# Dealing the compression's first product to four 32-column quarters of the matrix array

## The edit

The 32 products of each of keys and values are dealt to four accumulators instead of one. The products of the weight chunk `c` (0 to 3, eight products each) are written to partitions 32c to 32c+15 of the bank, and so use columns 32c to 32c+15 of the array. The loops are swapped, so that consecutive products go to different quarters. ScalarE makes four copies of 16x512 instead of one (three of them into the new tile `hcs`), and VectorE adds the four before the GELU. The number of products, their sizes and the loads of `w1` stay as they were.

```diff
--- before.py
+++ after.py
@@ -269,6 +269,8 @@
         rbias = small2[:, 64:128]
         IDY = small2[:, 0:64]
 
+
+        hcs = at(11008, 3 * 512).rearrange("p (c f) -> p c f", c=3)
         w2 = hct
         pe_raw = at(45056, 256).rearrange("p (w l) -> p w l", w=2)
         lq = at(45312, 256).rearrange("p (w d) -> p w d", w=4)
@@ -823,7 +825,9 @@
                 first_evac(n)
 
             act.wait_ge(hc_done, 1)
-            act.activation(hcx[0:16, :], bank[4][0:16, :], ACT.Copy).then_inc(hc_copied, 1)
+            for c in range(4):
+                act.activation(hcx[0:16, :] if c == 0 else hcs[0:16, c - 1, :], bank[4][32 * c:32 * c + 16, :],
+                               ACT.Copy).then_inc(hc_copied, 1)
             first_evac(COMPRESS)
             act.wait_ge(hc_cubic, 1)
             act.activation(hcu[0:16, :], hcu[0:16, :], ACT.Tanh, scale=math.sqrt(2 / math.pi)).then_inc(hc_tanh, 1)
@@ -1080,7 +1084,9 @@
                                   ALU.add).then_inc(pe_added, 1)
             split_lower(4)
 
-            dve.wait_ge(hc_copied, 1)
+            for c in range(1, 4):
+                dve.wait_ge(hc_copied, c + 1)
+                link(dve.tensor_tensor(hcx[0:16, :], hcx[0:16, :], hcs[0:16, c - 1, :], ALU.add))
             link(dve.tensor_tensor(hcu[0:16, :], hcx[0:16, :], hcx[0:16, :], ALU.mult))
             link(dve.tensor_scalar(hcu[0:16, :], hcu[0:16, :], 0.044715, 1.0, ALU.mult, ALU.add))
             dve.tensor_tensor(hcu[0:16, :], hcu[0:16, :], hcx[0:16, :], ALU.mult).then_inc(hc_cubic, 1)
@@ -1601,11 +1607,11 @@
             for w in range(2):
                 pe.wait_ge(pe_added, w + 1)
                 pe.wait_ge(w1_in[w], 16 * NW1)
-                for c in range(NW1):
-                    for a in range(ND):
-                        la = c * ND + a
-                        last = mm(bank[4][0:16, 256 * w:256 * w + 256], KV[:, w, la, :], w1_chunk(w, c)[:, a, :],
-                                  start=(la == 0), stop=(la == NW1 * ND - 1))
+
+                for a in range(ND):
+                    for c in range(NW1):
+                        last = mm(bank[4][32 * c:32 * c + 16, 256 * w:256 * w + 256], KV[:, w, c * ND + a, :],
+                                  w1_chunk(w, c)[:, a, :], start=(a == 0), stop=(a == ND - 1))
             last.then_inc(hc_done, 1)
             for n in range(COMPRESS, len(FIRST) - 1):
                 group(G0 + n, FIRST[n])
```

## The program it belongs to

```python
NSA_KV, NSA_BLOCK, HEAD_DIM, NSA_CMP_HIDDEN = 2, 64, 64, 256      # SEQ = 512, so NB = 8

def compress(kv, pe, w1, w2):
    kb = kv.reshape(B, NB, NSA_BLOCK, HKV, dh) + pe[None, None, :, None, :]
    kb = kb.transpose(0, 1, 3, 2, 4).reshape(B, NB, HKV, NSA_BLOCK * dh)
    return jax.nn.gelu(kb @ w1) @ w2

kc = compress(k_cmp, pe_k, w1_k, w2_k)
vc = compress(v_cmp, pe_v, w1_v, w2_v)
```

## Where the time went without the edit

| | |
|---|---|
| time, median of 3 | 1498.86 us (1498.26 to 1503.97) |
| profiled execution: time / span | 1504.23 / 1502.5 us |
| mean granted TensorE clock | 0.977 of full |
| busy: TensorE, weight loads, VectorE, ScalarE, GpSimd | 94%, 65%, 59%, 45%, 21% |

### One profiled run, no edit

One profiled execution on the slowest core, in us unless ns is written; L12 is line 12 of the kernel. 1 busy time (PEld: TensorE's weight loads), 2 busy tenths in 40 slices (PEclk: granted clock), 3 DMA queues, 4 the chain that ended last, 5 costly groups with the idle time before them and its releaser, 6 DMA issues. The chain is left out here.

```text
span 1502.5 us, 18793 instructions
## 1 busy us (share of the span) xinstructions
PE 1416.3 (94%) x6452; PEld 984.0 (65%) x6452; DVE 890.9 (59%) x1670; ACT 680.8 (45%) x1040; POOL 319.2 (21%) x200
## 2 busy tenths in 40 slices
PE   7999999999997998999989999999999999999955
PEld 5577777667775587844457777666766766766622
DVE  3123555545564476368856766766766766666428
ACT  3234445545555351120046566556566565565300
POOL 1000000000000000000014434434434434434153
PEclk9999999999999999799999999999999999999978
DMA  9411211213203636422259999999999999999366
GB/s 307 151 57 57 84 57 58 84 50 119 85 29 72 209 112 218 143 110 109 88 190 333 363 366 361 350 359 359 356 362 355 351 354 351 351 357 340 139 255 260
DMA packets 103983, 327.14 MB, mean 218 GB/s; under 512 B 15792, under 2 KB 55280, under 8 KB 79344
## 3 DMA queue, kind: packets, MB, share of 16 engines
q1 hardware_dynamic: 79568, 269.37, 50.4%
q0 software_dynamic: 22848, 56.66, 10.4%
q10 hardware_dynamic: 1504, 0.30, 0.1%
HBM read 313.69 MB, written 37.75 MB: 234 GB/s over the span
## 5 line engine op out<-in xcount | busy, mean ns | idle before, releaser
L1302 DVE TENSOR_TENSOR halves<-floats,halves 128x4096 fp32r<-128x4096 f32 x64 | 283.2, 4425 | 152.5 <-ACT halves L952 152.5
L697 POOL DMA_INDIRECT y_rows<-floats,small x64 | 202.8, 3169 | 377.6 <-ACT floats L986 358.3
L1931 PE MATMUL bank<-floats,floats 128*128 128x512 f32 x512 | 233.8, 599 | 6.7 <-issue 2.3
L1907 PE MATMUL bank<-halves,halves 128*128 128x512 f32 x512 | 231.9, 453 | 3.1 <-DVE halves L1404 1.7
L952 ACT ACTIVATE halves<-floats 128x4096 fp32r<-128x4096 f32 x64 | 231.7, 3621 | 0.0
L1568 PE MATMUL bank<-halves,halves 128*128 128x512 f32 (+3 forms) x552 | 206.2, 374 | 4.0 <-DVE halves L1059 1.7
L1909 PE MATMUL bank<-halves,halves 128*128 128x512 f32 x512 | 202.0, 394 | 0.0
L1570 PE MATMUL bank<-halves,halves 128*128 128x512 f32 (+3 forms) x552 | 201.7, 365 | 0.0
L1569 PE MATMUL bank<-halves,halves 128*128 128x512 f32 (+3 forms) x552 | 201.3, 365 | 0.0
L1908 PE MATMUL bank<-halves,halves 128*128 128x512 f32 x512 | 199.6, 390 | 0.0
L1931 PEld LDWEIGHTS bank<-floats,floats 128*128 128x128 f32 x512 | 92.2, 190 | 104.2 <-issue 97.6
(11 more groups left out here) (253 smaller groups left out, 1937.2 us busy)
## 6 DMA issues: line engine op xcount, KB each, us to landing
floats<-in_exp_w_gate_dram SPq DMA_DIRECT2D x64, 1024.0 KB, 7.9
floats<-in_exp_w_up_dram SPq DMA_DIRECT2D x64, 1024.0 KB, 16.1
floats<-in_exp_w_down_dram SPq DMA_DIRECT2D x64, 1024.0 KB, 16.6
floats<-in_w_in_dram SPq DMA_DIRECT2D x24, 1024.0 KB, 5.5
floats<-in_nsa_w_k_dram SPq DMA_DIRECT2D x4, 1024.0 KB, 13.5
floats<-in_nsa_w_v_dram SPq DMA_DIRECT2D x4, 1024.0 KB, 9.9
gate_rows<-floats POOLq DMA_DIRECT2D x16, 256.0 KB, 3.6
floats<-gate_rows SPq DMA_DIRECT2D x4, 1024.0 KB, 24.2
```

The lines of the kernel that those rows point to most:

```text
L697: pool.indirect_dma_start(y_dram, bass.IndirectOffsetOnAxis(ap=idyr[0:CAP, r:r + 1], axis=0), y[0:CAP, r % 2, :], None, bounds_check=last_ ...
L1302: dve.tensor_tensor(gu_lower(r), gu_raw(r), gu_upper(r), ALU.subtract).then_inc(e_lower, 1)
L1907: mm(dst, xgh[:, r % 2, k, :], wh[:, :, k, :], start=(k == 0), stop=False)
L1931: last = mm(bank[5 + half][:, :], hT[:, r % 2, k, :], dn[:, k, 512 * half:512 * half + 512], start=(k == 0), stop=(k == NF - 1))
```

## Timing with the edit

New time over old: 0.9846, so faster.

The changed kernel took 1483.18 us (median of 4, 1471.28 to 1484.94) against 1501.41 us (median of 4, 1498.26 to 1506.21) of the kernel before: a ratio of 0.9846, with a 95% interval of 0.9802 to 0.989. It is faster by 1.1 to 2.0%. The profiled execution has a span of 1480.2 us against 1502.5 us before.

A forecast was written before the change was run, and what follows sets the result against it. TensorE was taken to bound this stretch, by streaming columns. The product falling from 27.8 to 8.5 us saves 19.3 us, additions hidden: 1498.9 - 19.3, about 1479.5 us; predicted 1480 us, between 1475 and 1488, chance 0.93 for faster.

The forecast's parts named there:

- The pace of one stream: Compression's first product: 128 matmuls 217 ns apart fill 27.8 us, paced by streaming 256 columns into one place, not by loads.
- The data are there: Weight chunk sent after the compression's last weights has landed by 52.66 us, so the product's earlier second half finds its data.
- Two streams seen, four forecast: First product: four column groups stream side by side as two do in attention jobs, about 54 ns an instruction, 7 us.
- imperfect filling: First product: 1 to 2 us added to the 7 us, giving 8.5 us instead of 27.8 us, 19.3 us less.
- The weaker form: First product: only two streams run at a time, 13.9 us remain and the time is 1485 us; no separate chance given.
- The hidden additions: Before the GELU: three copies and three adds, 3.8 us, hidden in 12.8 us between GELU's result and TensorE's need of it.
- The strongest way to the other side: First product: each column group change waits for the previous instruction's end, 48.5 us, total 1519.6 us; slower overall had chance 0.02.
- should simply start earlier: Stages after the product follow one another and start earlier; no further gain or loss was put in the sum.

The follow-up runs named there:

- the second set: The changed kernel unaltered, run once more beside the kernel before on one chip: 1481.47 us against 1502.76 us, ratio 0.9869.

## Afterwards

### Why the prediction was right

**The main cause.** The change takes 20.7 us from TensorE's path. The 128 matmul instructions of the compression's first product last 7.10 us together and not 27.80 us, since four streams of them run at once, each through a quarter of the array's columns, while each instruction still takes 379 ns. TensorE had no pause there before or after, so the stages behind it start earlier by as much: in the profiled executions the transposes that take up the GELU's result start 19.8 us earlier, which is 20.7 us less a start of the product that was 0.9 us later. The other runs of code that is the same up to the product started it between 50.1 and 52.4 us, so that 0.9 us is not the change's.

**The pace of one stream.** The prediction read from a spacing of 217 ns at a duration of 379 ns that the product is bound by streaming 256 columns into one place of the array, and not by its weight loads. With two accumulators in two column groups the product took 13.99 us and with four 7.10 us, against 27.80 us with one. That the pace goes with the columns that are streamed, the kernel before shows among the experts, where float32 instructions of 512 columns take 592 ns each:

```profile
802.53 3.60 PE L1931 MATMUL bank<-floats,floats 128*128 128x512 f32 x8
```

They start (3.60 - 0.59) / 7 = 0.43 us apart, twice the 217 ns at twice the columns. The loads did not take over as the limit either: the product's 128 loads of 97 ns would need 12.4 us one behind the other, and all of them lie within the 7.10 us, so loads overlapped as well. The Trainium skill, "TensorEngine Tiling (Array Packing)", section Theoretical Speedup, gives up to 4x for a stationary operand of at most 32 columns; the traces agree, with 27.80 / 7.10 = 3.9.

**The data are there.** The prediction took it that the second half's weights would be waiting although it starts earlier. They were: the chunk that is sent behind them was in use at 52.99 us, the second half starts at about 54.4 us (half of 7.10 us after 50.87 us), and the product ran without a gap.

**Two streams seen, four forecast.** The trace of the kernel before showed two column groups side by side in the attention jobs, in bursts of four instructions, and nothing with four groups; that four would do the same was argued from there and not shown. The step from two to four held: 54 ns an instruction were forecast and 6.7 us / 127 = 53 ns were measured from the first start to the last. The allowance of 1 to 2 us for imperfect filling was not needed, so this term was 1.4 us too large: the product took 7.1 us where 8.5 us were forecast, and the saving was 20.7 us where 19.3 us were forecast. The weaker form (two streams at most, 13.9 us) did not come.

**The hidden additions.** Three copies and three adds were priced at 3.8 us and put into a distance of 12.8 us between the GELU's result and its reader, the transposes on TensorE. With the four copies and three adds put in alone, the product left with its one accumulator, the reader started at the same distance from the product's start within 0.1 us. Not even the distance was used: the GELU's last step starts 6.84 us after the product's end with the additions and without them. So nothing was paid, as forecast, but the place where the work hides was not the one named. The lines of ScalarE in the kernel after show the place:

```profile
63.67 0.60 ACT L811 ACTIVATE floats<-bank 128x512 f32<-128x512 f32 x1 [3.19 <-PE bank L1576]
64.17 0.61 ACT L833 ACTIVATE floats<-floats 16x512 f32<-16x512 f32 x1
```

ScalarE's tanh (L833) stands in program order behind the copy of the next projection group (L811), which has to wait for TensorE. VectorE's cubic term, which the tanh reads, was ready at 80.24 us before the change and that copy began at 83.44 us; after the change it is 63.25 and 63.67 us. The additions filled a wait that was there already, and nearly all of it: 0.4 us are left. More work there would have delayed the GELU's last step, with the 12.8 us to its reader behind it.

**The strongest way to the other side.** The prediction's case against itself: a change of column group that makes each instruction wait for the one before would have given 48.5 us for the product; nothing of it is seen. Alternation is on the contrary what the gain needs: with all eight products of a quarter issued before those of the next the product took 21.87 us, and the kernel's ratio to the kernel before was 0.9961 (0.9927 to 0.9995).

**The later stages and the total.** That the later stages "should simply start earlier" is true for their work and leaves out the clock. Here are the granted clocks of the same work in the two kernels, from the first attention scores to those of the next job, and from the branches to the index products. First the kernel before, then the kernel after:

```profile
104.30:110.70 6.40, 6.36 (x34) 5.00 (x34) 4.58 (x12) 2.93 (x9) 0.00 (x0) 1.00 0.35 120
517.00:690.10 173.10, 165.26 (x641) 117.55 (x640) 104.12 (x253) 41.44 (x50) 3.72 (x6) 0.93 0.43 157
```

```profile
84.60:92.50 7.90, 7.90 (x34) 6.15 (x34) 4.77 (x12) 2.89 (x9) 0.00 (x0) 0.78 0.28 96
498.30:668.60 170.30, 162.50 (x641) 115.52 (x640) 104.15 (x253) 41.57 (x50) 3.71 (x6) 0.95 0.43 159
```

The first stretch is 1.5 us longer after, at a clock of 0.78 of full instead of 1.00, and the second 2.8 us shorter, at 0.95 instead of 0.93. The first takes the lead of 19.8 us down to 18.2 us at the last attention scores (466.7 and 448.5 us). The second takes it from 18.7 to 21.5 us, and it is 22.3 us at the end; the remaining 1.3 us are spread over other stages, 0.6 us of them a shorter wait for a DMA before the branches (6.1 after 6.7 us). The second stretch is no gain of the change: in a second profile of the changed kernel the second stretch had 0.93 and took 173.2 us, as before the change. Among executions with a mean granted clock of 0.984 to 0.986 the kernel before had spans of 1492.5, 1492.0 and 1490.7 us and the changed kernel 1469.5 and 1473.3 us, 20.3 us less in the mean; among those at 0.975 to 0.979 it is 1502.7 us (nine) and 1481.8 us (six), 20.9 us less. That is the product's 20.7 us again, so nothing of size was lost or won behind it.

1480 us were forecast, 1483.18 us and in the second set 1481.47 us were measured. That the forecast lies so near is in part luck: its sum began at 1498.86 us, the kernel before measured 1501.41 us and 1502.76 us beside the changed one, and the saving of the product was put 1.4 us too low. As differences of medians, 19.3 us were forecast and 18.2 and 21.3 us measured.

### What to carry to other kernels

A product whose stationary operand has as few columns as the 16 here leaves room for three more beside it in the array. If its sum can be split, deal the parts to accumulators at partitions 0, 32, 64 and 96 of a PSUM bank: here the product became 3.9 times as fast for three copies and three adds of 16x512. Let neighbours in the queue go to different quarters, since with eight products in a row to one quarter only about four instructions at each change overlapped and the product took 21.87 us, and place the copies and adds where an engine waits anyway.

### What the runs showed of the hardware that was not expected

**TensorE takes matmuls from further down its queue, but only a little.** With all eight products of a quarter issued before those of the next, the next quarter's first instructions ran beside the last of the quarter before, and each of the seven changes of quarter saved 0.85 us, four instructions of 217 ns. In the changed kernel four matmuls of the four quarters start together at 50.9 us and the next four at about 51.1 us, although each float32 product stands in the trace as two matmuls, so that in program order the first four belong to two quarters:

```profile
L1613 PEld LDWEIGHTS bank<-floats,floats x8: 92/94/96, 50.9 to 50.9; 128*16 128x16 f32 x8
L1613 PE MATMUL bank<-floats,floats x4: 390/390/390, 50.9 to 50.9; 128*16 128x256 f32 x4
```

The Trainium skill, "TensorE: Matmul & The Clock Gate", section Part 3: Packing small matmuls, lets weight loads be pulled ahead of matmuls under way, where they go to another row group or to the background weight buffer, and has matmuls start and end strictly in program order. The first part agrees with the trace (eight weight loads start by 50.95 us, for four matmuls); with the second neither these four nor the start of a new quarter at 53.54 us, when by its pace the old one had three instructions left, go together, and here the measurement decides. The trace doesn't name the quarter of an instruction, so this is read from the pace of 217 ns in one quarter.

**The same work takes other times as the clock is granted.** From the branches to the index products the six profiled executions took 173.1, 170.3, 173.2, 165.6, 170.6 and 163.6 us at mean granted clocks of 0.93, 0.95, 0.93, 0.98, 0.95 and 0.99 (the kernel before, the changed kernel twice, the quarters one after the other, two accumulators instead of four, the copies and adds with one accumulator). That 9.6 us of spread is half of the change's effect and has nothing to do with it.

**A drop of the clock that two profiles share.** In both profiles of the changed kernel, and in none of the other four, TensorE was granted 1.2 instead of 2.4 GHz soon after the first scores of the attention (the clock was 0.50 from 86 to 88 us in the first). Ahead of it TensorE had waited 1.71 us for a copy of ScalarE, but it had done so in the other four profiles too, where the clock stayed at 1.00. What sets the drop off stays open, and two profiles don't show that it belongs to the change; its price here is the 1.5 us above (7.9 us where the same work took 6.4 us).
